# Weighing x for the SSD state on VectorE in two halves instead of on GpSimd

### Which function is being tuned?

```python
acum = jnp.cumsum(dtc * a.reshape(G, R), axis=2)
decay = jnp.exp(jnp.where(causal, acum[:, :, :, None] - acum[:, :, None], -jnp.inf))
cb = jnp.einsum('bclgn,bcsgn->bclsg', cc, bc)
mix = cb[..., None] * decay * dtc[:, :, None]
y_diag = jnp.einsum('bclsgr,bcsgrp->bclgrp', mix, xc)
decay_to_end = jnp.exp(acum[:, :, -1:] - acum)
chunk_states = jnp.einsum('bclgn,bclgr,bclgrp->bcgrpn', bc, decay_to_end * dtc, xc)
# scan over chunks: h = exp(acum[-1]) * h + chunk_state;  y_off = C h * exp(acum)
y = y_diag + y_off + d_skip * x
```

### What was edited?

The weighing leaves GpSimd's list and joins VectorE's as two instructions of twelve heads (768 elements) each: one after the second mix, one after the third. Each half of the state product waits for its half alone; the other readers of `xw`'s signal are pointed at the second half. The order on ScalarE and TensorE stays as it is.

```diff
@@ state_mm, on TensorE
-            wait(e, ssd_pool, c, "xw")
+            wait(e, ssd_dve, c, "xw", jj)
@@ chan_tok, on ScalarE (chunk_scales and the last rows_in are changed likewise)
-            wait(e, ssd_pool, 2 * t - 3, "xw")
+            wait(e, ssd_dve, 2 * t - 3, "xw", 1)
@@ VectorE
+        def weigh_x(e, c, jj):
+            if not is_chunk(c):
+                return
+            t, j = c // 2, c % 2
+            n = H // 2
+            wait(e, ssd_dve, t, "w2")
+            wait(e, chan_act, t, "tok", 2 if jj else 1)
+            wait(e, ssd_mm, c - 1, "state", jj)
+            e.tensor_tensor(xw[:, jj * 768:(jj + 1) * 768].rearrange("p (h d) -> p h d", h=n),
+                            x_tok[t % 2][:, j, jj * 768:(jj + 1) * 768].rearrange("p (h d) -> p h d", h=n),
+                            heads(w2[t % 2][:, j * H + jj * n:j * H + (jj + 1) * n], n),
+                            ALU.mult).then_inc(*ssd_dve.did(c, "xw", jj))
                 mix(e, c, 0)
                 y_off(e, c, 1)
                 mix(e, c, 1)
+                weigh_x(e, c, 0)
                 state_step(e, c, 0)
                 gated(e, c, 0)
                 mix(e, c, 2)
+                weigh_x(e, c, 1)
                 y_off(e, c, 2)
                 mix(e, c, 3)
@@ GpSimd
-        def weigh_x(e, c):
-            if not is_chunk(c):
-                return
-            t, j = c // 2, c % 2
-            wait(e, ssd_dve, t, "w2")
-            wait(e, chan_act, t, "tok", 2)
-            wait(e, ssd_mm, c - 1, "state", 1)
-            e.tensor_tensor(xw[:].rearrange("p (h d) -> p h d", h=H), x_tok[t % 2][:, j, :].rearrange("p (h d) -> p h d", h=H),
-                            heads(w2[t % 2][:, j * H:(j + 1) * H], H), ALU.mult).then_inc(*ssd_pool.did(c, "xw"))
                 decay_state(e, c)
-                weigh_x(e, c)
                 state_terms(e, c, 1)
```

More of the change, by code:

```diff
@@ L1417, in chunk_scales @@
             wait(e, ssd_act, t, "sm")
-            wait(e, ssd_pool, c - 3, "xw")
+            wait(e, ssd_dve, c - 3, "xw", 1)
             e.tensor_tensor(w2[t % 2][:], sm[t % 2][:, 1, :], dt_tok[t % 2][:], ALU.mult).then_inc(*ssd_dve.did(t, "w2"))
@@ L2079, in _ @@
                     wait(e, ssd_mm, NCH - 3, "ydiag", 5)
-                    wait(e, ssd_pool, NCH - 3, "xw")
+                    wait(e, ssd_dve, NCH - 3, "xw", 1)
                     e.dma_start(out=xrow[NCH + 3], in_=x2s[384:512, :]).then_inc(*xrow_ld[2].did())
```

### What does the profiler show before the change?

How to read it: one execution, slowest core, us unless ns; L and a number is a source line. 1 busy time by engine, 2 the same in 40 slices (tenths; PEclk the granted TensorE clock), 3 DMA queues, 4 the chain that set the end, 5 groups by cost and what they waited for, 6 DMA issues and landing times. The chain is left out here.

```text
span 1248.3 us, 30271 instructions; the slowest of 8 cores (1235.4 to 1248.3 us)
## 1 busy us (share of the span) xinstructions
PE 1093.1 (88%) x8103; PEld 647.8 (52%) x8103; DVE 888.4 (71%) x1687; ACT 843.3 (68%) x1864; POOL 451.5 (36%) x923
## 2 busy tenths in 40 slices
PE   3278878888998888989897889999999899989996
PEld 2156556666666666666564434444445344545542
DVE  2237778888888888888776439936993699268852
ACT  3178768787787778778786158846884588467731
POOL 4112444455344453554354048502550264013300
PEclk9979989999999999999999899999999999989999
DMA  9671292222212121122169759613002300221012
GB/s 161 122 98 34 45 164 74 73 77 85 76 47 86 53 94 69 53 77 78 52 132 180 147 133 161 110 68 135 1 1 84 119 1 2 85 77 35 2 46 85
DMA packets 55690, 100.66 MB, mean 81 GB/s; under 512 B 8065, under 2 KB 35641, under 8 KB 55412
## 3 DMA queue, kind: packets, MB, share of 16 engines
q0 software_dynamic: 20640, 30.07, 16.6%
q1 hardware_dynamic: 34166, 65.64, 16.1%
q10 hardware_dynamic: 718, 3.02, 0.8%
HBM read 104.09 MB, written 25.76 MB: 104 GB/s over the span
## 5 line engine op out<-in xcount | busy, mean ns | idle before, releaser
L2477 PE MATMUL ps<-hnA,WA 128*128 128x512 bf16 x1408 | 311.8, 382 | 8.4 <-DVE hnA L2242 6.0
L2235 DVE SCALAR_TENSOR_TENSOR A<-R,vecB,A 128x512 f32<-128x512 f32 x352 | 243.8, 748 | 36.3 <-ACT A L2381 29.7
L2477 PEld LDWEIGHTS ps<-hnA,WA 128*128 128x128 bf16 x1408 | 136.8, 98 | 172.6 <-issue 14.6
L1464 DVE SCALAR_TENSOR_TENSOR Acc<-Rst,vecA,Acc 128x256 f32<-128x256 f32 x384 | 172.3, 514 | 53.7 <-ACT Acc L1051 43.2
L2364 POOL COPY halo<-R 128x2 f32<-128x2 f32 x176 | 85.0, 483 | 285.3 <-ACT R L2380 279.2
L490 PE MATMUL ps<-hnA,WA 128*128 128x256 bf16 x1280 | 172.3, 282 | 10.8 <-ACT Acc L1051 9.7
L2290 PE MATMUL ps<-w_dn_sb,actT 128*128 128x512 bf16 x704 | 155.3, 379 | 1.8 <-DVE actT L2226 1.8
L490 PEld LDWEIGHTS ps<-hnA,WA 128*128 128x128 bf16 x1280 | 124.6, 101 | 39.3 <-issue 16.4
L2380 ACT ACTIVATE R<-ps 128x512 f32<-128x512 f32 x176 | 105.2, 598 | 55.6 <-PE ps L2477 42.3
L2381 ACT ACTIVATE A<-ps,vecB 128x512 f32<-128x512 f32 x176 | 136.2, 774 | 0.0
L1820 POOL COPY Rst<-halo 128x3 f32<-128x3 f32 x128 | 30.7, 242 | 275.1 <-DVE Acc L1464 259.6
(11 more groups left out here) (263 smaller groups left out, 1926.6 us busy)
## 6 DMA issues: line engine op xcount, KB each, us to landing
WA<-w_up POOLq DMA_DIRECT2D x10, 1024.0 KB, 19.4
xres<-x_p SPq DMA_DIRECT2D x16, 512.0 KB, 5.0
x2s<-xres SPq DMA_DIRECT2D x16, 512.0 KB, 2.8
WA<-x2s SPq DMA_DIRECT2D x16, 512.0 KB, 4.2
y_p<-WA SPq DMA_DIRECT2D x16, 512.0 KB, 2.7
xin<-x_p SPq DMA_DIRECT2D x14, 512.0 KB, 4.4
Hs<-st_ssm SPq DMA_DIRECT2D x48, 128.0 KB, 2.1
ssm_s<-Hs SPq DMA_DIRECT2D x48, 128.0 KB, 1.7
```

The lines of the kernel that those rows point to most:

```text
L1464: e.scalar_tensor_tensor(Acc[n % 6], Rst[n % 4][:, k:k + T1], cw(k, CONV_ORDER[n % 16]), Acc[n % 6], ALU.mult, ALU.add).then_inc(*conv_dve ...
L2235: e.scalar_tensor_tensor(At(half, fc), Rt(half, fc)[:, k:k + T2], fw(k, cc), At(half, fc), ALU.mult, ALU.add).then_inc(*up_dve.did(t, fc, ...
L2477: m = e.matmul(ps[:, 2 * half + fc % 2, :].rearrange("p (a b) -> p a b", a=2), w_up_of(kc, cc), hnA[:, :, kc, :], start=kc == 0, stop=kc == 7)
```

### How long did it take before?

| What | Value |
|---|---|
| Three runs, median (lowest to highest) | 1249.53 us (1246.66 to 1249.89) |
| The profiled execution, its own time / span of its slowest core | 1249.9 us / 1248.3 us |
| Busy over the span: PE, DVE, ACT, POOL | 1093.1 us (88%), 888.4 us (71%), 843.3 us (68%), 451.5 us (36%) |
| Busy from 500 to 550 us (mixer): PE, DVE, ACT, POOL | 45.78, 42.94, 38.69, 24.62 us |
| `xw` on GpSimd (L1834), 16 times, shortest / median / longest | 2.760 / 2.945 / 3.077 us, from 116.1 to 668.7 us |
| `mix` on VectorE (L1446), 128 instructions | 78.0 us, shortest / median / longest 0.275 / 0.410 / 4.849 us |
| Waits from 200 to 670 us: VectorE's `mix` for ScalarE's exponentials | 24.9 us, 31 times |
| Waits from 200 to 670 us: TensorE's `ydiag` for VectorE's `mix` | 10.5 us, 18 times |

### What happened to the run time?

New time over old: 0.9899, so faster.

| | before | after |
|---|---|---|
| Median of the runs on the same chip | 1249.71 us | 1236.98 us |
| Ratio after / before, 95% interval | | 0.9899 [0.988, 0.9917] |
| Median span of the eight cores in the profiled execution | 1243.8 us | 1233.3 us |
| First FFN matmul, median of the eight cores | 732.6 us | 722.2 us |

The kernel is 1.0% faster, 12.7 us. The FFN starts 10.4 us sooner and the median core ends 10.5 us sooner, so the mixer gave all of that. The time of a run is that of its slowest core, which in these two executions ended 4.5 us behind the median core before and 1.8 us behind it after. Of the four timed runs of the changed kernel one was slow (1375.55 us, one die at a granted clock of 0.81 to 0.83); the ratio leaves it out, and the median, which counts it, would be 1236.62 us without it.

The account below looks back on a forecast made before the run. The prediction took TensorE and VectorE together to pace the mixer. About 8 us gained on the path less some 3 us given back led from 1249.71 us to a forecast of 1244 us, range 1234 to 1256 us.

Parts of the forecast that it names:

- the weighing on GpSimd holds VectorE: Mixer: VectorE's bf16 mix does not finish while GpSimd weighs x; holds of 1.97 and 0.73 us per pair of chunks.
- VectorE's own account: Mixer, VectorE: about 22 us of holds removed, 29 us of weighing added, so by work alone it loses about 7 us.
- about 1 us gained in each pair of chunks: Mixer's path: added halves partly fill VectorE's waits or replace the hold, gaining about 1 us per pair, 8 us in all.
- some 3 us were given back: Mixer: mixes also wait for ScalarE's exponentials, and GpSimd's next instructions meet the second half, costing some 3 us.
- the slot at about 36 us: Mixer: one chunk's slot is about 36 us long, paced by TensorE and VectorE together.
- The fear of the other side: Mixer: holds move to other GpSimd instructions, half of 29 us added VectorE work delays gating; about 1263 us.

### Why the prediction had the direction right and the size too small

**The main cause.** While GpSimd weighed x (2.95 us in one instruction), VectorE's instructions that read two operands from SBUF and came upon it did not finish. Where such a hold stood in front of TensorE it cost the kernel time, and that was so in few of the mixer's slots (a slot is the stretch of one chunk): in chunk 1 and in the last chunks, while in the middle other waits took the place of the hold. With VectorE weighing in chunk 1 alone the kernel took 1242.23 us, 6.4 us less by the ratio of 0.9949; in chunks 13 to 15 alone 1245.51 us (3.1 us less); in chunks 2 to 12 alone 1246.09 us (2.6 us less, with an interval that reaches to no change). With VectorE weighing everywhere and GpSimd doing an unused copy of it in chunks 1, 13, 14 and 15 the kernel took 1248.92 us, the time of before. With that copy VectorE and ScalarE waited no longer for GpSimd than in the changed kernel (17.7 and 22.1 us from 100 to 730 us). So it is the collision that cost, not the work and not a late GpSimd. In chunk 1 the order of GpSimd's work shows the same: with x still weighed on GpSimd everywhere and only four loads issued after the weighing instead of ahead of the decay, the kernel took 1244.93 us, 4.4 us less.

**Right: that the weighing on GpSimd holds VectorE.** The prediction read it off mixes that ended just after the weighing. The same trace shows what is spared: the scaling of the inter-chunk output, with one operand in PSUM, took its usual 0.69 us at 501.83, while the weighing ran from 500.74 to 503.72. By the Trainium skill, SBUF — State Buffer, "Who interferes with whom", a VectorE instruction with two SBUF inputs and a GpSimd instruction that reads SBUF exclude each other, and the first to start keeps the other out for its whole length. By that rule the traces agree in these rows, and both ways: in the changed kernel, where VectorE's half was first, GpSimd's decay of the state took 2.03 instead of 1.52 us. The long hold of chunk 1 fits it less well, as the last section tells.

**Off in size: VectorE's own account.** 22 us of holds were to go and 29 us of weighing to come, so that VectorE would lose 7 us by work alone. The mix lost 28.2 us (78.0 to 49.8), the squares of the gated output 2.1 us (24.3 to 22.2), and the halves took 33.3 us: 0.95 us each when undisturbed, up to 1.39 us when they meet GpSimd. By these rows VectorE works about 3 us more, not 7, and its busy time over the whole kernel went from 888.4 to 886.0 us, so that it lost nothing.

**Wrong: about 1 us gained in each pair of chunks, eight pairs alike.** This term, 8 us of which some 3 us were given back, was read from one pair at 500 to 540 us and carried over to all. In the middle the eleven slots gained 1.3 us in all, from 411.6 to 410.3 us; with VectorE weighing in them alone the kernel gained 2.6 us. There the freed time turned into waits: in an odd chunk VectorE stood 2.17 us before the gating where it had not waited. Chunks 1, 13 and 14 gave 11 us by their slots, where the share of their three pairs was about 2 us. In chunk 1 GpSimd issues four loads for 3.06 us, then decays and weighs back to back; the second mix took 5.37 us, TensorE waited 3.91 us, and the slot was 43.9 us instead of 38.4 us. In chunk 14 the second square of the gated output took 2.92 us under the weighing of chunk 15 and 0.79 us after the change, and the slot went from 28.42 to 25.55 us. The longest mix, 4.849 us, stood in the profile before; where it stood was not looked up. What the prediction had read gave 1.3 to 2.6 us; that the kernel came out clearly faster rests on holds that it had not read, and to that extent the direction was luck. The prediction also put the slot at about 36 us, where the eleven middle ones took 37.4 us each; no term of its sum uses that.

**Wrong by omission: TensorE's clock.** The prediction has no term for it. In the kernel before, core 3, TensorE was busy for 4.48 of the 10 us from 150 to 160 us, and then the granted clock fell. The busy time of the engines in stretches of 10 us; the third number from the end is the granted clock:

```profile
150.00:160.00 10.00, 4.48 (x70) 3.72 (x67) 8.30 (x10) 9.19 (x29) 9.37 (x11) 1.00 0.61 123
160.00:170.00 10.00, 6.99 (x64) 5.16 (x63) 6.41 (x17) 5.84 (x17) 1.25 (x3) 0.70 1.00 158
170.00:180.00 10.00, 9.55 (x52) 5.62 (x51) 6.39 (x16) 5.42 (x12) 2.75 (x8) 0.79 1.07 175
```

The same stretches of the changed kernel, core 3:

```profile
150.00:160.00 10.00, 6.75 (x103) 5.69 (x101) 8.45 (x14) 9.34 (x31) 8.02 (x11) 1.00 0.62 120
160.00:170.00 10.00, 6.72 (x60) 4.61 (x60) 8.62 (x22) 8.73 (x25) 2.51 (x7) 1.00 1.05 164
170.00:180.00 10.00, 8.95 (x69) 6.56 (x67) 9.22 (x20) 6.53 (x16) 5.97 (x15) 1.00 1.01 157
```

and of the changed kernel, core 5:

```profile
160.00:170.00 10.00, 9.43 (x47) 5.51 (x48) 6.42 (x16) 6.16 (x14) 2.57 (x7) 0.70 1.02 152
```

0.70 and 0.79 mean that part of the stretch ran at 1.2 and not at 2.4 GHz. In the changed kernel chunk 1's slot took 37.66 us on core 3, where the clock stayed up, and 40.38 us on core 5, where it fell to 0.70. In the kernel before it fell on every core between 150 and 180 us, and stood at 0.84 to 0.89 over the slot. How much of the 5.5 us that this slot gained is the wait itself is seen at a like clock, 0.96 over the slot: with GpSimd weighing in chunk 1 it took 41.7 and 42.0 us (one core each of the runs with VectorE weighing in chunks 2 to 12 and in chunks 13 to 15), and on four cores of the changed kernel 37.8 to 39.3 us. That is 2.4 to 4.2 us for the wait; the rest went with the clock.

**The range.** The measured 1236.98 us lies inside 1234 to 1256 us, but the gain of 12.7 us is more than twice the 5.5 us that were forecast. The fear of the other side, that added VectorE work delays the gating and costs 13 us, did not come: TensorE's waits from 200 to 670 us for VectorE's mix fell from 10.5 us (core 3 before) to 4.1 us (core 7 after), and the wait for the gating that came up was 2.8 us.

### What carries over to other kernels?

An engine off the path can still lengthen another's instructions, and this reads as busy time of the victim: compare the longest instruction of a group with its median, and look up where the longest stands. A hold read in one period must be read again in the first and last ones, where loads and missing stages change who meets whom; here the two ends of the mixer held most of what could be won. Before work is moved to another engine, the instruction that makes it collide may be moved: issuing four loads after the weighing instead of ahead of it gave 4.4 of the 12.6 us and left the work where it was.

### What did the runs show of the hardware that was not expected?

- VectorE's second mix of chunk 1 was held through two GpSimd instructions in a row: it ended at 158.99, after the decay (154.60 to 156.12) and the weighing (156.03 to 158.83). Its held half took 4.849 us, so it had started at 154.14, while GpSimd was still issuing the last of the four loads (to 154.63). In the odd chunks of the middle a mix that met the decay came through between the two. Why VectorE got its turn there and not in chunk 1 stays open. By the rule of the Trainium skill, SBUF — State Buffer, "Who interferes with whom", the second waits for the first; in chunk 1 the mix waited for two that started after it, and the measurement stands. A middle chunk of the kernel before, core 3, where the weighing follows at 533.47:

```profile
532.04 1.47 POOL L1846 TENSOR_TENSOR H<-H,cdecH 128x768 f32<-128x768 f32 x1
532.47 1.32 DVE L1446 TENSOR_TENSOR EM<-EM,CBsb 128x512 bf16<-128x512 bf16 x1
```

- The hold also goes the other way. With VectorE's half of the weighing at 154.00, GpSimd's decay of the state took a third longer than the 1.52 us above; the timeline of the changed kernel, core 3, GpSimd:

```profile
154.24 2.03 POOL L1851 TENSOR_TENSOR H<-H,cdecH 128x768 f32<-128x768 f32 x1
```

- An instruction that nobody needs, on an engine that is idle two thirds of the time, can cost the kernel about its own length: four of 2.4 to 2.6 us, 10 us together, cost 11.9 us by the medians.
